# A small filter network moves from the mixing stage to an earlier feed-forward stage

**Profile.** One profiled execution on the slowest core, in us unless ns is written; L12 is line 12 of the kernel. 1 busy time (PEld: TensorE's weight loads), 2 busy tenths in 40 slices (PEclk: granted clock), 3 DMA queues, 4 the chain that ended last, 5 costly groups with the idle time before them and its releaser, 6 DMA issues.

```text
span 1979.2 us, 28955 instructions
## 1 busy us (share of the span) xinstructions
PE 1912.8 (97%) x10960; PEld 1832.7 (93%) x10960; DVE 1457.3 (74%) x2441; ACT 792.8 (40%) x1317; POOL 285.1 (14%) x247
## 2 busy tenths in 40 slices
PE   7999999999989999999999999989999899999998
PEld 4999998887879999999999999978878899999998
DVE  4899888778765568888888888877787555774445
ACT  4323236434452353332453333543445334433333
POOL 3201014210002021010231010322000111100002
PEclk9999999999999999999999999999999999999999
DMA  8777664332222346666465656432313223543332
GB/s 327 275 244 239 222 202 148 112 99 94 94 69 78 115 181 198 206 198 216 162 245 192 201 193 211 149 131 94 112 68 106 73 96 128 192 149 127 128 120 82
DMA packets 82959, 310.64 MB, mean 157 GB/s; under 512 B 9460, under 2 KB 10890, under 8 KB 82080
## 3 DMA queue, kind: packets, MB, share of 16 engines
q1 hardware_dynamic: 80064, 298.77, 44.5%
q0 software_dynamic: 2784, 10.41, 1.6%
HBM read 306.26 MB, written 2.88 MB: 156 GB/s over the span
## 4 chain that ended last, share of the span: by engine, by line
PE 86%; DVE 9%; ACT 3%; issue 2%; DMA 0%; POOL 0%; SPq 0%; DVEq 0%; ACTq 0%; POOLq 0%
PE bank L1473 48%; PE ps_att L1473 28%; PE ps_br L1473 2%; DVE lo L885 2%; ACT hi L619 1%; PE ps_att L1489 1%; DVE areaG L1316 1%; PE ps_o L1756 1%; DVE tiny L1269 1%; PE ps_att L1738 1%; PE ps_att L1729 1%; DVE areaE L1300 1%; ACT pr L816 1%; DMA areaG<-w_ada 0%; PE ps_o L1792 0%
## 5 line engine op out<-in xcount | busy, mean ns | idle before, releaser
L619 ACT ACTIVATE hi<-raw 128x1024 fp32r<-128x1024 f32 (+1 forms) x396 | 431.4, 1092 | 590.1 <-PE bank L1473 325.4
L885 DVE TENSOR_TENSOR lo<-raw,hi 128x1024 fp32r<-128x1024 f32 (+1 forms) x396 | 520.1, 1315 | 88.6 <-ACT hi L619 87.9
L1473 PE MATMUL bank<-h_hi,hi 128*128 128x384 f32 (+1 forms) x1536 | 536.2, 349 | 15.6 <-issue 7.3
L1473 PE MATMUL bank<-h_lo,hi 128*128 128x384 f32 (+1 forms) x1536 | 521.1, 339 | 0.0
L1473 PE MATMUL bank<-h_hi,lo 128*128 128x384 f32 (+1 forms) x1536 | 521.0, 339 | 0.0
L1473 PEld LDWEIGHTS bank<-h_hi,hi 128*128 128x128 f32 x1536 | 292.4, 190 | 37.6 <-issue 24.5
L1473 PEld LDWEIGHTS bank<-h_lo,hi 128*128 128x128 f32 x1536 | 292.4, 190 | 1.0
L1473 PEld LDWEIGHTS bank<-h_hi,lo 128*128 128x128 f32 x1536 | 292.1, 190 | 0.0
L1473 PE MATMUL ps_att<-h_hi,hi 128*128 128x386 f32 (+1 forms) x736 | 248.7, 338 | 1.0 <-DVE lo L885 1.0
L1473 PE MATMUL ps_att<-h_hi,lo 128*128 128x386 f32 (+1 forms) x736 | 248.3, 337 | 0.0
L1473 PE MATMUL ps_att<-h_lo,hi 128*128 128x386 f32 (+1 forms) x736 | 248.3, 337 | 0.0
(11 more groups left out here) (260 smaller groups left out, 2493.7 us busy)
## 6 DMA issues: line engine op xcount, KB each, us to landing
raw<-w_main SPq DMA_DIRECT2D x332, 512.0 KB, 4.1
areaM<-w_ada SPq DMA_DIRECT2D x132, 512.0 KB, 3.4
raw<-w_fused SPq DMA_DIRECT2D x64, 640.0 KB, 3.9
areaG<-w_ada SPq DMA_DIRECT2D x12, 512.0 KB, 8.9
areaO<-c_rep SPq DMA_DIRECT2D x3, 1024.0 KB, 7.8
areaE<-bias POOLq DMA_DIRECT2D x2, 1024.0 KB, 6.3
x<-x_in SPq DMA_DIRECT2D x1, 1536.0 KB, 6.8
y_out<-areaM SPq DMA_DIRECT2D x8, 192.0 KB, 2.0
```

Of the source, the lines that this page charges most:

```text
L619: act.activation(hi[:, slot, 0:width(base)], raw[:, slot, 0:width(base)], ACT.Copy).then_inc(hi_ready, 1)
L885: dve.tensor_tensor(lo[:, slot, 0:w], raw[:, slot, 0:w], hi[:, slot, 0:w].bitcast(F32), ALU.subtract).then_inc(lo_ready, 1)
L1473: last = pe.matmul(dst, wt[:, slot, w], ac[:, c, 0:cols], start=c == 0 and k == 0, stop=c == chunks - 1 and k == 2)
```

**Old kernel.**

| what | value |
| --- | --- |
| median of three runs | 1982.84 us (1981.48 to 1983.18) |
| the profiled execution, its own time | 1981.47 us |
| its span | 1979.2 us |
| TensorE (PE) busy | 1912.8 us, 97% |
| VectorE (DVE) busy | 1457.3 us, 74% |
| ScalarE (ACT) busy | 792.8 us, 40% |
| GpSimd (POOL) busy | 285.1 us, 14% |
| TensorE's share of the chain that ended last | 86% |

**Computes.**

```python
def hyena_filters(L, lp):
    tn = jnp.arange(L, dtype=F32) / L
    ang = 2.0 * math.pi * tn[:, None] * jnp.arange(1, HY_FREQS + 1, dtype=F32)[None, :]
    z = jnp.concatenate([tn[:, None], jnp.cos(ang), jnp.sin(ang)], axis=-1)       # L x 33
    w = lp['hy_sin_freq'].astype(F32)
    g = jnp.sin(w * (z @ lp['hy_w1'].astype(F32) + lp['hy_b1'].astype(F32)))       # L x 64
    g = jnp.sin(w * (g @ lp['hy_w2'].astype(F32) + lp['hy_b2'].astype(F32)))
    hfil = (g @ lp['hy_w3'].astype(F32)).reshape(L, HY_ORDER, 2, HY_WIDTH)
    ...
def trunk_layer(x, cond, lp, l, ctx_cache):
    ...
    x = x + 0.5 * g1 * swiglu(h, lp['ffn1_w1'], lp['ffn1_w3'], lp['ffn1_w2'])
    h = rmsnorm(x, lp['norm_mix']) * (1 + sc2) + sh2
    mix, ctx_out = token_mixing(h, lp, l, ctx_cache)      # calls hyena_filters
    ...
```

**Change tried.** The network leaves the mix plan. Its inputs are loaded with the layer's other tables, into parts of the key tile `kt` that are free then, and its two matmuls, two argument passes and two sines are issued in the down stage of the second third of the layer's first feed-forward. VectorE still makes the first step of an argument (add and scale, out of PSUM), GpSimd the rest, in which one fused step becomes a multiplication and a subtraction. ScalarE loads the sine table there and the Silu table after it; the norm ahead of the mix loads the table of Exp where it loaded that of Sin. The key tile's last part now holds the network's output, so the eviction of projection 13 waits for the last filter product.

```diff
 def mix_plan():
-    fil = [0.5, ("sinmlp", 0), 8.0, ("sinmlp", 1), 5.5]
+    fil = [5.5]
...
-        fg = areaF[:, 2560:2560 + T]
+        fg = kt[:, 4, 0:T]
...
+        def net(j):
+            rows = slice(0, HY_HID * (j + 1))
+            return rows, kt[rows, 3, 0:T], kt[rows, 0, 0:T], kt[rows, 1, 0:T]
...
-                act.preload_act_table(ACT.Sin if p.which == 1 else ACT.Silu)
+                act.preload_act_table(ACT.Exp if p.which == 1 else ACT.Silu)
...
+            def sine(l, j):
+                rows, arg, _, _ = net(j)
+                act.wait_ge(mlp_arg, 2 * l + j + 1)
+                act.activation(fg[rows, :], arg, ACT.Sin).then_inc(mlp_sin, 1)
...
+                if p.third == 1 and p.ffn == 0:
+                    act.preload_act_table(ACT.Sin)
+                    for j in range(C):
+                        split(p.n0 + j + AHEAD)
+                        if j in (3, 7):
+                            sine(p.l, j // 4)
+                    act.preload_act_table(ACT.Silu)
+                    return
...
                         if o == 0 and tk == 0:
-                            act.wait_ge(mlp_in, 16 * 4 * (l + 1))
+                            act.wait_ge(rate_in, 16 * (l + 1))
                             link(act.activation(rate, rate, ACT.Exp))
...
+            def first_argument(l, j):
+                rows, arg, _, _ = net(j)
+                dve.wait_ge(mlp_mm, 2 * l + j + 1)
+                if j:
+                    dve.wait_ge(mlp_sin, 2 * l + 1)
+                f, b = (vv[rows, V_MLP + 3 * l + i:V_MLP + 3 * l + i + 1] for i in (0, 1 + j))
+                dve.tensor_scalar(arg, ps_s[rows, 0:T], b, f, ALU.add, ALU.mult).then_inc(mlp_first, 1)
...
                         split(p.n0 + j + AHEAD)
+                    if p.third == 1 and p.ffn == 0 and j in (0, 4):
+                        first_argument(p.l, j // 4)
                     add_to_x(p.n0 + j, j)
...
-                        if k == 10:
-                            dve.wait_ge(mlp_sin, 2 * (l + 1))
+                        if k == 13:
+                            dve.wait_ge(taps_mm, 3 * (l + 1))
...
-                        link(dve.tensor_scalar(f_turn, f_arg, 1.0 / (2 * math.pi), ROUND, ALU.mult, ALU.add))
-                        link(dve.tensor_scalar(f_turn, f_turn, ROUND, None, ALU.subtract))
-                        for part in (TWO_PI_A, TWO_PI_B, TWO_PI_C):
-                            link(dve.scalar_tensor_tensor(f_arg, f_turn, -part, f_arg, ALU.mult, ALU.add))
-                        dve.tensor_scalar(f_arg, f_arg, PI_DOWN, -PI_DOWN, ALU.min, ALU.max).then_inc(mlp_arg, 1)
...
+            def arguments(l, j):
+                _, arg, turn, step = net(j)
+                pool.wait_ge(mlp_first, 2 * l + j + 1)
+                part(pool.tensor_scalar(turn, arg, 1.0 / (2 * math.pi), ROUND, ALU.mult, ALU.add))
+                part(pool.tensor_scalar(turn, turn, ROUND, None, ALU.subtract))
+                for angle in (TWO_PI_A, TWO_PI_B, TWO_PI_C):
+                    part(pool.tensor_scalar(step, turn, angle, None, ALU.mult))
+                    part(pool.tensor_tensor(arg, arg, step, ALU.subtract))
+                pool.tensor_scalar(arg, arg, PI_DOWN, -PI_DOWN, ALU.min, ALU.max).then_inc(mlp_arg, 1)
...
+                network = p.third == 1 and p.ffn == 0
+                if network:
+                    pe.wait_ge(mlp_in, 16 * 3 * (p.l + 1))
+                    pe.matmul(ps_s[0:HY_HID, 0:T], fw1, z_t, start=True, stop=True).then_inc(mlp_mm, 1)
...
                 for j in range(2, C):
+                    if network and j == 4:
+                        pe.wait_ge(mlp_sin, 2 * p.l + 1)
+                        pe.matmul(ps_s[:, 0:T], fw2, fg[0:HY_HID, :], start=True, stop=True).then_inc(mlp_mm, 1)
                     ready(p.n0 + j)
                     tile(p.n0 + j, g_hi, g_lo, k, T)
```

More of the change, by code:

```diff
@@ L402, in build @@
         hab = areaG[:, 1536:2048]
-        z_t = areaG[0:HY_EMB, 2048:2048 + T]
-        fw1 = areaG[0:HY_EMB, 2432:2496]
-        fw2 = areaG[0:HY_HID, 2496:2624]
+        z_t = kt[0:HY_EMB, 1, 0:T]
+        fw1 = kt[0:HY_EMB, 2, 0:HY_HID]
+        fw2 = kt[0:HY_HID, 2, 64:192]
+        def net(j):
+            rows = slice(0, HY_HID * (j + 1))
+            return rows, kt[rows, 3, 0:T], kt[rows, 0, 0:T], kt[rows, 1, 0:T]
         f_inv = pr[:, :, :].rearrange("p a t -> p (a t)")[:, 0:512].rearrange("p (g c) -> p g c", g=2)
@@ L457, in build @@
         lam_exp, lam_dot = sem("lam_exp"), sem("lam_dot")
-        mlp_in, tables_in = sem("mlp_in"), sem("tables_in")
+        mlp_in, tables_in, rate_in = sem("mlp_in"), sem("tables_in"), sem("rate_in")
+        mlp_first, mlp_part = sem("mlp_first"), sem("mlp_part")
         filt_in, ctx_in, bias_ready = sem("filt_in"), sem("ctx_in"), sem("bias_ready")
@@ L773, in mix @@
                         act.activation(g_hi[:, c, :], merged[:, c, :], ACT.Copy).then_inc(h_hi_ready, 1)
[L774 to L777, removed]
                     elif kind == "taps":
@@ L1358, in _, with part @@
         def _(pool):
+            parted = [0]
+            def part(ins):
+                parted[0] += 1
+                ins.then_inc(mlp_part, 1)
+                pool.wait_ge(mlp_part, parted[0])
+            def arguments(l, j):
[7 more added lines that the diff above has]
+                pool.tensor_scalar(arg, arg, PI_DOWN, -PI_DOWN, ALU.min, ALU.max).then_inc(mlp_arg, 1)
             def up(p):
@@ L1381, in norm @@
                     pool.wait_ge(tile_done, p.n0)
[L1382 to L1385, removed]
+                    pool.dma_start(rate, logdecay[l]).then_inc(rate_in, 16)
                 for c in range(C):
@@ L1399, in layer_loads @@
                 pool.dma_start(vt[:, 3, :], vctx[l]).then_inc(ctx_in, 16)
+                pool.dma_start(z_t, zt).then_inc(mlp_in, 16)
+                pool.dma_start(fw1, mlp_w[l, 0:HY_EMB, 0:64]).then_inc(mlp_in, 16)
+                pool.dma_start(fw2, mlp_w[l, 0:HY_HID, 64:192]).then_inc(mlp_in, 16)
                 pool.wait_ge(ctx_in, 64 * (l + 1))
@@ L1451, in _ @@
                     up(p)
+                elif p.kind == "down" and p.third == 1 and p.ffn == 0:
+                    for j in range(2):
+                        arguments(p.l, j)
                 elif p.kind == "mix":
@@ L1640, in mix @@
                         tile(at, o_hi[:, buf(br)], o_lo[:, buf(br)], 2, T, off=D, out=ps_br)
[L1641 to L1648, removed]
                     elif kind == "pair":
```

**Effect.** The edit hardly moved the run time (+0.39%).

The changed kernel took 1989.65 us (median of 6 runs, 1987.38 to 1990.37), the kernel before 1981.26 us (6 runs, 1980.09 to 1983.18): ratio 1.0039, interval 1.0029 to 1.005. It is 8.4 us slower. The profiled execution of after has a span of 1987.7 us, 8.5 us more than that of before.

What follows compares the result with a forecast made beforehand. TensorE, busy 97% of the span, was taken to bound the kernel. Layer 0 gains about 1.9 us, layer 1 0.8, a late sine may take back about 1: some 1.5 us gained, 1981.3 us, range 1976.5 to 1988.

Steps and rivals of the forecast that it cites:

- GpSimd's nine steps: Down stage: nine dependent argument steps on GpSimd, about 1.1 us each, should just fit before the fifth tile.
- The window of 11.5 us: Down stage: some 11.5 us between VectorE's first pass and the fifth tile, near 225 us, for GpSimd's steps.
- A late sine: Down stage: a sine arriving late may take back about 1 us of the gain.
- The way to slower that the forecast named: Both layers: GpSimd steps 1.6 us, TensorE waits 3 us before fifth tile, lower clock, near 1990 us; slower chance 0.18.
- The network's own four matmuls in a full stage: Down stage, where TensorE is full: the network's four matmuls cost about 1.7 us per layer.
- The mix: Mix gains: layer 0 gaps 1.1, sum waits 1.0, lower clock perhaps 1.5 us; layer 1 0.85 and 1.65 us.
- The first filter products wait: Layer 0's mix: TensorE waits about 3.1 us for DFT tables issued at 343.0 us, landing 5.2 us later.
- The place of the first filter products: Mix: with 14 of 51.9 pacing units gone, first pair moves from after twelve quarter tiles to six, near 345.1 us.

**Why the prediction was wrong.**

The main cause of the 8.4 us: in both layers the network's second matmul stands ahead of the fifth tile of the down stage, and the sine it reads is late, because GpSimd needs 12.7 and 13.2 us for the nine dependent steps of the argument. TensorE, which had been busy without a gap there, waits 1.32 us in layer 0 and 4.62 us in layer 1, and its clock then falls to the lower level: the matmuls behind the wait lose 1.77 and 1.98 us. That is 9.7 us, more than the whole loss. With four of the nine steps left out the kernel took 1980.53 us, and the two down stages lost 4.5 us instead of 14.3. With the second matmul one tile later it took 1980.46 us, and with the steps on VectorE at the same place 1980.72 us, each beside 1981.17 us for the kernel before and 1989.65 us for the changed one. Any of the three takes the loss away.

The forecast was 1981.3 us with a range up to 1988; the median came out at 1989.65.

- **GpSimd's nine steps, said to take about 1.1 us each and just to fit in 11.5 us: this step failed.** The price came from a single 384-wide subtraction of this engine, 1.10 us. But the chain took 12.7 and 13.2 us, 1.41 and 1.47 us a step, because it runs beside VectorE's work. The profiles show how: each step that began while VectorE ran one of its 1024-wide operations with two inputs ended a fixed time after that operation (77 of the 128 steps recorded, no exception), so a multiplication of 1.17 us became one of up to 2.04. The other 51, undisturbed, took 0.50 to 1.19 us; made of such steps with gaps of 0.09 us the chain would take about 9.4 us, an estimate, so as a mean of undisturbed steps the price was right. No run took VectorE's work away to isolate it.
- The Trainium skill, "GPSIMD Engine Reference", section "4.1 Engine selection", says that an operation with one input runs at roughly line rate there and that two-input ones are about twice as slow as on VectorE. The undisturbed steps agree only in part: one-input steps with two operations in them took 0.50 us (on VectorE 0.35), but those with a single operation 1.17 us (on VectorE 0.35 again), more than the two-input subtraction, 1.01 us (VectorE's fused step with two inputs 0.57).
- The Trainium skill, "Perfetto Trace Analysis", section "Optimizing Scalar/DVE Operations", warns that moving work between VectorE and GpSimd may not help, as both use one read port of SBUF. The trace agrees: one and the same form took 1.17 us undisturbed and up to 2.04 us behind a two-input operation of VectorE.
- **The window of 11.5 us, read in layer 0 and used for both layers: right for layer 0, wrong for layer 1.** There GpSimd starts 8.5 us after the network's first matmul instead of 5.7, because VectorE's first pass stands behind a modulation, the last gate of the up stage, the new load of the sine table (1.28 us) and a split. A chain of about the same length so became a wait of 4.6 us instead of 1.3. Only 8.7 us were left there, less than even the undisturbed chain of 9.4.
- **A late sine, said to take back about 1 us in all: mis-sized.** It took 5.9 us of waits, and some 3.8 us of lower clock behind them.
- **The way to slower that the forecast named (steps of 1.6 us beside a busy VectorE, waits of 3 us in both layers, the lower clock after them, 1990 us) is what happened**, with 1.41 and 1.47 us, 1.3 and 4.6 us, and 1989.65 us. Slower by over 0.2% had been given a chance of 0.18. That the time agrees so closely is in part luck, as the waits are split otherwise than it said.
- **The network's own four matmuls in a full stage, said to cost 1.7 us a layer: right.** With the argument on VectorE, where nothing waits, the first costs 0.88 us and the second 0.94. The whole stages lose a little more there, 2.3 and 2.1 us.
- **The mix, said to gain about 6 us over both layers before those matmuls are paid: 6.5 us in the changed kernel, but only 4.1 to 4.8 us in the three runs that took the late sine away (all but 0.5 us of wait) and left the mix as it was.** So the agreement in the changed kernel is in part luck, and without a late sine the gain forecast would still not have come. Two things differ. The first filter products wait 2.2 us for the DFT tables in the changed kernel and 3.6 to 3.8 us in those three (3.1 forecast), since in the changed kernel a stretch at the lower clock ahead of them, from 348.5 to 351.7 us, used up part of the wait. And late in layer 0's mix the changed kernel and all four runs with an altered one gain 1.5 us, because matmuls of 0.52 us in the kernel before (549.7 to 551.8 us) take 0.34, but those three lose 0.8 to 1.2 us again at another slow stretch, near 575 us. Why the clock falls in one run and not in the other there is open.
- The place of the first filter products was forecast from 14 of 51.9 units of pacing gone, and as a move from after twelve quarter tiles to after six. The two plans give 8.5 of 46.4, and 13 quarter tiles before. Six in the changed kernel is right, and the time derived from it, near 345.1 us, doesn't hang on the slip.
- Where no sine is late, the change is worth nothing: about 4.5 us lost in the two down stages against the gains of the mix, ratios 0.9995 to 1.0001. The network's second matmul was in TensorE's way at its old place, but the first stood in a gap there and was free.

Open: the first main matmul of the changed kernel's profile starts 0.2 us later and the difference reaches 0.75 us before the second down stage. The four runs with an altered kernel scatter there between -0.4 and 0.7 us, so it may be chance.

**What to carry to other kernels.**

A chain of dependent steps that moves to another engine has to be priced beside the work that will run next to it, and laid against the point where the busy engine needs its end, in each place where it runs: here 12.7 us against 11.5 us in one layer (214.19 to 226.2, less 0.5 for the sine) and 13.2 us against 8.7 in the other (1182.25 to 1191.47, less 0.5). A price taken from one instruction gave about 10. Where the needing instruction can go a little later, do that first: one tile (4.2 us) was worth 9 us. And work put into a stage in which TensorE never idles costs its full time there; here that alone, about 4.5 us, ate the 4.1 to 4.8 us that the mix gave back.

**What the runs showed of the hardware.**

- A step of the chain on GpSimd that began while VectorE ran a 1024-wide operation with two inputs from SBUF ended 1.02 to 1.05 us after that operation (multiplication or subtraction of a constant), 0.85 to 0.88 us after it (subtraction of two tiles) or 0.36 to 0.37 us after it (minimum and maximum): 77 steps in four profiles. The 51 that began at other times took 1.17 to 1.19, 1.01 to 1.02 and 0.50 to 0.51 us. VectorE's operations are stretched too: the modulation that began at 217.51 us, during a GpSimd step, took 1.89 us; the median of those that began beside an idle GpSimd is 1.22.
- Undisturbed, GpSimd's one-input step of 384 numbers a partition took 0.50 us with two operations in it and 1.17 us with one, with 64 partitions as with 128.
- Between two GpSimd steps joined by a semaphore lie about 0.09 us (215.97 to 216.05, 217.22 to 217.30).
- A wait of 1.32 us, with a short pair of matmuls behind it, was followed by the lower clock: matmuls of 0.52 instead of 0.33 us from 229.24 to past 231.80 us. A wait of 0.49 us in the same stage, with the second matmul one tile later, was not.
- One and the same row of gaps at the start of layer 0's mix (1.39, 1.65 and 0.17 us idle) was followed by the lower clock in the changed kernel and with the filter at its old place, and by the full clock in the three runs without a late sine: the gaps just before do not settle it alone.
